# Expert weights dealt to the partitions in runs of two rows (or half a w_down row): 4 KB pieces in place of 2 KB in a Trainium2 decoder block

## The diff under test

The model width of an expert's up weights was dealt to the partitions so that one matmul step k took rows k*128 to k*128+127. Now partition p holds rows 16p to 16p+15, and a load brings two neighbouring rows of one matrix (4 KB in one piece) of four experts; w_up comes in one load and w_up_gate in the next. For w_down partition p holds rows 4p to 4p+3, and a piece is half a row (1024 columns, 4 KB), where it was 512 columns. The number of transfers and their size (1 MB) stay. The order of the rows in `normed`, in g_moe's copy and in the transpose of the activations is changed to match. TensorE waits for both transfers of a load before its first matmul, as each transfer now holds two whole experts' share. The down projection finishes two output blocks at a time, so that `combine_block` runs for blocks 0 and 1 in the second half and for 2 and 3 at the end. The first `gather` waits until all of `normed` is made.

```diff
--- before.py
+++ after.py
         normed = part(qkv_flat, 0, TT, D)
+        normed_rows = part(qkv_flat, 0, TT, KD, P)
...
-        up_d = [w[0].rearrange("(g e) (k p) n -> k g p e n", e=SIDE, p=P) for w in (w_up_gate, w_up)]
-        down_d = w_down[0].rearrange("(g e) (f u p) (b n) -> b f u g p e n", e=SIDE, u=2, p=P, n=BLK)
+        up_d = [w[0].rearrange("(g q e) (p j k) n -> j q g p e (k n)", q=2, e=SIDE // 2, p=P, k=PAIR)
+                for w in (w_up_gate, w_up)]
+        down_d = w_down[0].rearrange("(g q e) (p f) (c n) -> c f q g p e n", q=2, e=SIDE // 2, p=P, n=PAIR * BLK)
...
-                    return [w[n, ahead:][g] for w in up_d]
+                    return [up_d[1 - n % PAIR][n // PAIR, q, ahead:][g] for q in range(2)]
                 n -= KD
-                return [down_d[n // 2, n % 2, u, ahead:][g] for u in range(2)]
+                return [down_d[n // (FF // P), n % (FF // P), q, ahead:][g] for q in range(2)]
...
+                pool.dma_start(g_moe_rows[:], g_moe.rearrange("a (p k) -> (a p) k", p=P)).then_inc(route_in, 16)
...
-                def wait_half(n, q):
+                def wait_slot(n):
                     s = (n + RING) % MOE_RING
                     turns = m * MOE_TURNS + (n // MOE_RING + 1 + (TURN_MOE if s < RING else 0))
-                    pe.wait_ge(slot_full[s][q], turns * 16)
-                    return slot(s)[:, 4 * q:4 * q + 4]
+                    for q in range(2):
+                        pe.wait_ge(slot_full[s][q], turns * 16)
+                    return slots[s].rearrange("p (e k n) -> p e k n", e=SIDE, n=BLK)
...
-                    if q % 2 == 0:
-                        pe.wait_ge(normed_made, TT * (q // 2 + 1))
                     if q >= 2:
                         pe.wait_ge(xg_made, m * KH + q - 1)
                     for k in range(2):
                         for t in range(TT):
-                            mm = pe.matmul(bank[2 + q % 2][:, k * P:(k + 1) * P],
-                                           normed[:, t, (2 * q + k) * P:(2 * q + k + 1) * P],
+                            mm = pe.matmul(bank[2 + q % 2][:, k * P:(k + 1) * P], normed_rows[:, t, 2 * q + k],
                                            pick[:, 0, t], start=(t == 0), stop=(t == TT - 1))
                     mm.then_inc(gathered, 1)
 
                 pe.wait_ge(picks_made, m + 1)
                 pe.wait_ge(added, m * 2 * TT * 2 + 1)
+                pe.wait_ge(normed_made, TT * OUT_BLOCKS)
                 gather(0)
-                for k in range(KD):
-                    if k % 2 and k < KD - 1:
-                        gather(k // 2 + 1)
-                    if k == 12:
+                for n in range(KD):
+                    pair, w = n // PAIR, 1 - n % PAIR
+                    if n == 12:
                         pe.wait_ge(places_made, m + 1)
                         for t in range(TT):
                             mm = pe.transpose(bank[5][:, t * P:(t + 1) * P], pick[:, 1, t], ident[:])
                         mm.then_inc(place_turned, 1)
-                    if k % 2 == 0:
-                        pe.wait_ge(xg_made, m * KH + k // 2 + 1)
-                    for w in (1, 0):
-                        weights = wait_half(k, w)
+                    if w:
+                        pe.wait_ge(xg_made, m * KH + pair + 1)
+                    elif pair < KH - 1:
+                        gather(pair + 1)
+                    weights = wait_slot(n)
+                    for kk in range(PAIR):
+                        k = PAIR * pair + kk
                         for j in range(SIDE):
                             c = slice(j * SLOTS, (j + 1) * SLOTS)
-                            mm = pe.matmul(bank[w][c, :], xgT[:, k, c], weights[:, j],
+                            mm = pe.matmul(bank[w][c, :], xgT[:, k, c], weights[:, j, kk],
                                            start=(k == 0), stop=(k == KD - 1),
                                            tile_position=(0, j * SLOTS))
                     mm.then_inc(slots_used, 1)
                 pe.wait_ge(act_made, m + 1)
                 for f in range(FF // P):
-                    mm = pe.transpose(bank[4][:, f * P:(f + 1) * P], act_sb[:, 1, f * P:(f + 1) * P], ident[:])
+                    mm = pe.transpose(bank[4][:, f * P:(f + 1) * P],
+                                      act_sb[:, 1].rearrange("p (r f) -> p f r", f=FF // P)[:, f], ident[:])
                 mm.then_inc(act_turned, 1)
                 pe.wait_ge(actT_made, m + 1)
                 pe.wait_ge(placeT_made, m + 1)
                 for n in range(2 * OUT_BLOCKS):
-                    b = n // 2
-                    for u in (1, 0):
-                        weights = wait_half(KD + n, u)
-                        f = 2 * (n % 2) + u
+                    half, f = n // (FF // P), n % (FF // P)
+                    weights = wait_slot(KD + n)
+                    for b in range(PAIR):
                         for j in range(SIDE):
                             c = slice(j * SLOTS, (j + 1) * SLOTS)
-                            mm = pe.matmul(bank[4 + b][c, :], actT[:, f, c], weights[:, j],
-                                           start=(f == 1), stop=(f == FF // P - 2),
+                            mm = pe.matmul(bank[4 + PAIR * half + b][c, :], actT[:, f, c], weights[:, j, b],
+                                           start=(f == 0), stop=(f == FF // P - 1),
                                            tile_position=(0, j * SLOTS))
                     mm.then_inc(slots_used, 1)
-                    if b and n % 2 == 0:
-                        combine_block(b - 1)
-                combine_block(OUT_BLOCKS - 1)
+                    if half and f < PAIR:
+                        combine_block(f)
+                for b in range(PAIR, OUT_BLOCKS):
+                    combine_block(b)
...
-                    act.activation(normed[:, t, b * BLK:(b + 1) * BLK], x_cols[:, t, b], ACT.Copy,
-                                   scale=rstd[:, t:t + 1]).then_inc(normed_made, 1)
+                    rows = slice(b * BLK // KD, (b + 1) * BLK // KD)
+                    act.activation(normed_rows[:, t, :, rows], x_cols[:, t, b].rearrange("p (r k) -> p k r", k=KD),
+                                   ACT.Copy, scale=rstd[:, t:t + 1]).then_inc(normed_made, 1)
...
-                    if b % 2:
-                        act.wait_ge(slots_used, m * LOADS + (RING + USED_MOE + KD + 2 * (b + 1)))
-                        act.activation(y_sb[:, b * BLK:(b + 1) * BLK], bank[4 + b][:], ACT.Copy).then_inc(y_act, 1)
+                    if b % 2 == 0:
+                        act.wait_ge(slots_used, m * LOADS + (RING + USED_MOE + KD + 2 * (b + 2)))
+                        act.activation(y_sb[:, (b + 1) * BLK:(b + 2) * BLK], bank[5 + b][:], ACT.Copy).then_inc(y_act, 1)
...
-                                      g_moe_sb[:, 2 * q:2 * q + 2].unsqueeze(2).broadcast_to([P, 2, P]),
+                                      g_moe_rows[:, 2 * q:2 * q + 2].unsqueeze(2).broadcast_to([P, 2, P]),
...
-                        dve.wait_ge(slots_used, m * LOADS + (RING + USED_MOE + KD + 2 * (b + 1)))
+                        dve.wait_ge(slots_used, m * LOADS + (RING + USED_MOE + KD + 2 * (b + 2)))
                         dve.tensor_copy(y_sb[:, b * BLK:(b + 1) * BLK], bank[4 + b][:]).then_inc(y_dve, 1)
```

More of the change, by code:

```diff
@@ L180, in decoder_block @@
         g_moe_sb = sb("g_moe_sb", [P, KD])
+        g_moe_rows = sb("g_moe_rows", [P, KD])
         w_route = sb("w_route", [P, KD, NG + NE])
@@ L667, in _ @@
                     if n == 1 and half == 0:
-                        pe.wait_ge(route_in, 16 * 5)
+                        pe.wait_ge(route_in, 16 * 6)
                     if 0 < n < OUT_BLOCKS - 1 and half == 1:
@@ L849, in _ @@
                                ACT.Copy).then_inc(mixT_made, 1)
-            act.wait_ge(route_in, 16 * 5)
+            act.wait_ge(route_in, 16 * 6)
             for n in range(OUT_BLOCKS):
@@ L1084, in _ @@
                 if n == 0:
-                    dve.wait_ge(route_in, 16 * 5)
+                    dve.wait_ge(route_in, 16 * 6)
                 if n == OUT_BLOCKS - 1:
```

## The computation

```python
hn = rms_norm(x, g_moe[l]).reshape(t_tok, d)
# a token's group (top 1 of 4), then its 2 experts of the group's 8, with weights: combine[t, e]
acc = jnp.zeros((t_tok, d), f32)
for e in range(N_EXPERTS):            # 32; w_up_gate, w_up: (32, 2048, 512); w_down: (32, 512, 2048)
    y_e = (jax.nn.silu(hn @ w_up_gate[l, e]) * (hn @ w_up[l, e])) @ w_down[l, e]
    acc = acc + combine[:, e:e + 1] * y_e.astype(f32)
x = x + acc.reshape(b, s, d).astype(x.dtype)
return rms_norm(x, g_final)
```

## Baseline

| | before |
|---|---|
| median of 3 runs | 1926.03 us (1922.14 to 1926.17) |
| span of the profiled execution | 1927.8 us |
| TensorE busy, matmuls | 1537.4 us (80%) |
| VectorE / ScalarE busy | 242.9 us / 213.4 us |
| DMA, mean over the span | 273 GB/s, 526.22 MB in 266361 packets |
| chain that ended last, by engine | PE 45%, SPq 40%, DMA 11% |

### Profiler output for the unedited kernel

How to read it: one execution, slowest core, us unless ns; L and a number is a source line. 1 busy time by engine, 2 the same in 40 slices (tenths; PEclk the granted TensorE clock), 3 DMA queues, 4 the chain that set the end, 5 groups by cost and what they waited for, 6 DMA issues and landing times.

```text
span 1927.8 us, 15988 instructions
## 1 busy us (share of the span) xinstructions
PE 1537.4 (80%) x6021; PEld 590.1 (31%) x6021; DVE 242.9 (13%) x615; ACT 213.4 (11%) x436; POOL 35.6 (2%) x99
## 2 busy tenths in 40 slices
PE   5999999999999999988666666766666666666664
PEld 3444444454544444542121121121221211211211
DVE  2000000233332110020100100100100101001002
ACT  1000000223233000020100100101100001001001
POOL 1000000000000000000000000000000000000000
PEclk8999999999999999988677787877876877878877
DMA  8343434333333454639999999999999999999996
GB/s 264 139 168 137 170 135 171 134 131 131 131 131 131 148 201 174 228 144 375 338 376 377 364 387 386 364 386 369 371 387 356 371 385 352 383 381 350 387 385 223
DMA packets 266361, 526.22 MB, mean 273 GB/s; under 512 B 10608, under 2 KB 10912, under 8 KB 265952
## 3 DMA queue, kind: packets, MB, share of 16 engines
q1 hardware_dynamic: 263328, 524.32, 76.4%
q0 software_dynamic: 384, 1.37, 0.3%
q10 hardware_dynamic: 2624, 0.21, 0.1%
HBM read 523.77 MB, written 2.10 MB: 273 GB/s over the span
## 4 chain that ended last, share of the span: by engine, by line
PE 45%; SPq 40%; DMA 11%; issue 2%; DVE 1%; ACT 0%; DVEq 0%; ACTq 0%
SPq L328 40%; PE bank L536 29%; DMA ring<-in_w_up_gate 7%; PE bank L657 6%; PE bank L639 6%; DMA ring<-in_w_down 2%; PE bank L734 1%; DMA g_mix_sb<-in_g_mix 1%; DMA gates<-in_w_down 1%; DMA qkv<-in_w_up_gate 1%; PE bank L701 0%; PE bank L610 0%; PE bank L569 0%; PE bank L751 0%; PE bank L712 0%
## 5 line engine op out<-in xcount | busy, mean ns | idle before, releaser
L536 PE MATMUL bank<-ring,hT 128*128 128x512 f32 x1280 | 556.3, 593 | 15.5 <-DVE hT L951 15.5
L536 PEld LDWEIGHTS bank<-ring,hT 128*128 128x128 f32 x1280 | 241.8, 191 | 307.3 <-issue 306.9
L734 PE MATMUL bank<-ring,hT 128*32 128x512 f32 x1024 | 184.6, 809 | 114.8 <-DMA ring<-in_w_up_gate 61.6
L751 PE MATMUL bank<-ring,small_mem 128*32 128x512 f32 x512 | 85.3, 755 | 69.5 <-DMA ring<-in_w_down 69.5
L734 PE MATMUL bank<-gates,hT 128*32 128x512 f32 x512 | 81.7, 725 | 47.1 <-DMA gates<-in_w_up_gate 29.1
L657 PE MATMUL bank<-ring,hT 128*128 128x512 f32 x256 | 111.3, 593 | 0.7 <-ACT hT L848 0.7
L712 PEld LDWEIGHTS bank<-small_mem,qkv 128*128 128x128 f32 x512 | 83.3, 247 | 92.5 <-issue 92.5
L639 PE MATMUL bank<-ring,qkv 128*128 128x512 f32 x256 | 110.4, 592 | 0.0
L712 PE MATMUL bank<-small_mem,qkv 128*128 128x128 f32 x512 | 97.2, 348 | 15.9 <-DVEq L1177 15.9
L734 PE MATMUL bank<-qkv,hT 128*32 128x512 f32 x512 | 76.4, 704 | 34.3 <-DMA qkv<-in_w_up_gate 17.2
L701 PE MATMUL bank<-hT,small_mem 128*128 128x512 f32 x128 | 91.6, 854 | 5.8 <-ACT hT L893 5.8
(11 more groups left out here) (201 smaller groups left out, 591.9 us busy)
## 6 DMA issues: line engine op xcount, KB each, us to landing
ring<-in_w_up SPq DMA_DIRECT2D x64, 1024.0 KB, 14.2
ring<-in_w_up_gate SPq DMA_DIRECT2D x64, 1024.0 KB, 14.4
ring<-in_w_down SPq DMA_DIRECT2D x64, 1024.0 KB, 16.7
ring<-in_w_in SPq DMA_DIRECT2D x48, 1024.0 KB, 7.3
ring<-in_w_gate SPq DMA_DIRECT2D x32, 1024.0 KB, 6.6
qkv<-in_w_up SPq DMA_DIRECT2D x32, 1024.0 KB, 14.2
qkv<-in_w_up_gate SPq DMA_DIRECT2D x32, 1024.0 KB, 14.3
gates<-in_w_up SPq DMA_DIRECT2D x32, 1024.0 KB, 14.4
```

The source lines that it names most:

```text
L536: mm = pe.matmul(bank[2 * j + t][:], hT[:, KH * half + k, t * P:(t + 1) * P], slot(s)[:, k], start=(step == 0 and k == 4 * q), stop=(step ...
L734: mm = pe.matmul(bank[w][c, :], xgT[:, k, c], weights[:, j], start=(k == 0), stop=(k == KD - 1), tile_position=(0, j * SLOTS))
L751: mm = pe.matmul(bank[4 + b][c, :], actT[:, f, c], weights[:, j], start=(f == 1), stop=(f == FF // P - 2), tile_position=(0, j * SLOTS))
```

## Expected

The prediction took the expert stage to be bound by the DMA engines. From 1926 us it took 47 for the higher rate and added 5 at both ends, with the dips unchanged: 1884 us, range 1862 to 1916.

## Measured

Change in run time: -4.4%.

The kernel after the change takes 1838.84 us (median, 1837.59 to 1839.97), against 1926.1 us in the same comparison for the kernel before. The ratio is 0.9559, 95% interval 0.9542 to 0.9576, so the change makes the kernel 87 us, or 4.4%, faster. It lies outside the forecast range of 1862 to 1916 us, on the fast side.

What follows compares the result with a forecast made beforehand.

Steps and rivals of the forecast that it cites:

- The direction: Whole kernel: faster, from 1926 to 1884 us; chances 0.83 faster, 0.05 the same, 0.12 slower.
- the bound: Expert stage: bound by the DMA engines, busy throughout at 375 GB/s while matmuls fill 131 of 200 us.
- the dips: Expert stage, once per group near the w_down loads: DMA rate falls, about 39 us in all, left unchanged.
- The level: Expert stage's undisturbed DMA rate: 4 KB pieces raise 387 to 406 GB/s, 386 MB taking 47 us less.
- The rival: Expert stage: pieces 32 KB apart read at about 360 GB/s, kernel 1967 us; chance of slower 0.12.
- The ends: First gather waits for all normalised input, 1 to 3 us; last load and block combining add 3; together about 5.

## Looking back

### Why the prediction was wrong on the size

The forecast was 1884 us, with a range down to 1862; 1838.8 us was measured. The direction and the bound were right. The term that was mis-sized is the dips in the DMA rate: they were carried over unchanged at 39 us, and they went to zero. They came from the addresses that the old order of w_down's rows gave its pieces: with the row orders changed and nothing else in the loads, the time fell by 35 us and the rate was flat.

**The bound.** The forecast said that the expert stage waits for the DMA engines, so that only a higher rate brings time. It does: the rate is 410 GB/s from end to end after the change, and TensorE's matmuls still fill only 136 of 200 us. Two of the four runs had a mean granted clock of 0.92 where the other two had 0.87, and were only 2 us faster.

**The level.** A piece is a contiguous run of memory that goes to one partition. The forecast took the level for 4 KB pieces from a line through those of 2 KB and the 8 KB rows of x, found 410 GB/s, lowered it to 406 and booked 47 us. The level measured is 410 GB/s, worth about 56 us. The undisturbed stretches of both traces show it, first 1222 to 1302 us of the kernel before, then 1200 to 1280 us of the kernel after:

```profile
DMA packets 15553, 30.89 MB, mean 386 GB/s; under 512 B 472, under 2 KB 472, under 8 KB 15553
```

```profile
DMA packets 8499, 32.77 MB, mean 410 GB/s; under 512 B 499, under 2 KB 499, under 8 KB 8499
```

In 80 us 16 engines moved 15553 - 472 = 15081 pieces of 2 KB, 84.9 ns each, and then 8499 - 499 = 8000 of 4 KB, 160.0 ns each. If the time of a piece is a fixed part and a part in proportion to its bytes, the fixed part is 2 x 84.9 - 160.0 = 9.8 ns. The Trainium skill, "DMA: Bandwidth & Descriptors", section "Why small descriptors are slow (HBM only)", puts a fixed overhead of about 3 cycles on each packet beside 32 bytes per cycle; an estimate from it is (2 x 67) / 131, or 2.3% more rate from 2 to 4 KB. By that rule the direction agrees with these traces, but they show 6%, and the measurement decides. The same page, section "iDMA fabric — 4 AXI ports for 8 engines, asymmetric across TPBs", reports 408.7 GB/s for one stream of 1 MiB loads with 4 KiB rows, and the 410 GB/s here agree.

That the forecast's line met 410 GB/s so closely is in part luck: it called 423 to 437 GB/s the rate of x in most slices, but only four of the ten slices from 1.8 to 7.8 us lie there. The forecast also had DMA standing still from 861 to 870 us, where the trace has it idle from about 858 to 867; the bytes left to load, 386 MB, are the same.

**The dips.** The forecast named them and said that they might shrink or grow with the new addresses, but booked no change. This was the failed step, and it is most of the miss: 39 us of 45. The DMA rate sagged once per group while w_down was read, down to 201 GB/s over 2 us. Two rows of the kernel before, the window 1206 to 1208 us and the issue of eight w_down transfers around it:

```profile
1206.00:1208.00 2.00, 2.00 (x6) 0.84 (x3) 0.00 (x0) 0.00 (x0) 0.00 (x0) 0.50 0.91 201
1198.43 24.27 SPq L328 DMA_DIRECT2D ring<-in_w_down  x8
```

The cause is the old order of w_down's rows, in which neighbouring partitions' pieces of one transfer lay 8 KB apart. The change deals w_down's rows so that they lie 32 KB apart. With only the row orders changed and the pieces left at 2 KB, the kernel took 1890.95 us against 1925.73, and the rate was a flat 387 GB/s; with the 4 us that its start comes later, the dips had cost 39 us. With w_down's old row order put back under 4 KB pieces, it took 1870.09 us, 31 more than the 1838.84 of the full change, and the dips were back. With w_down's pieces 16 KB apart it took 1865.39 us. With the up weights dealt 8 KB apart in 2 KB pieces, where they had been 32 KB apart, 1890.95 us became 2171.42.

**The rival.** The strongest case for slower was that pieces 32 KB apart are read worse than the solid run that the up weights had been, 1967 us. With 2 KB pieces 32 KB apart the rate is 387 GB/s, that of the solid run. Distance does matter, but of those tried 8 and 16 KB are the costly ones and 32 KB is free.

**The ends.** The forecast added 5 us: 1 to 3 for a first gather that waits for all of `normed`, and 3 at the end. Measured are 4.2 and 3.4, together 7.6. The start came out later for another reason than the forecast's. The wait by itself would have cost nothing: before the change the last write of `normed` began at 858.1 us and took 0.7, and the first gather began at 859.14. The writes became slower with their new order, 1140 ns each in place of 706, which is 3.5 us over the eight of them; the rest was there when the first of them began, at 852.5 us in place of 851.7. The end, from the landing of the last weights to the end of the span, took 22.7 us where it had taken 19.3, as forecast: the last load is used only when both transfers are in, and two output blocks are combined after it.

**The sum.** The measured time is the forecast's with three terms corrected: 1884 - 39 (dips) - 9 (410 and not 406 GB/s) + 3 (ends) = 1839 us, against 1838.8 measured. By runs, the row orders alone bring 35 us (with the later start already paid) and doubling the pieces on top of them 52 us (with the longer end already paid).

What stays open: the traces show the DMA engines as busy in the dips (a share of 0.91 at 201 GB/s), and no run shows what they wait for. The distance between pieces and the span of memory that one transfer touches changed together in every run, as 128 pieces of an expert at 8, 16 or 32 KB cover 1, 2 or 4 MB. Nor was it tried why the up weights lose so much more per byte at 8 KB than w_down; two matrices are read at the same offset there. For the level, pieces of 4 KB always came with transfers that hold two experts in place of four, so that the size of the pieces was not tried by itself; all 2 KB weights that came without dips did so at 387 GB/s and all of 4 KB at 410, in either row order.

### What to carry to other kernels

When a stage runs at the rate of the DMA engines, look at two things apart: the level in its undisturbed stretches, which went with the size of the pieces (387 GB/s at 2 KB, 410 at 4 KB), and the sags below it, which here came from the addresses of the pieces: how far apart those of neighbouring partitions lie, or the span that they cover. The matmul's inner dimension can be dealt to partitions in any order, so long as both operands agree, and dealing it in runs of rows changes piece size and distance for the price of one reordered copy. Before accepting a layout, measure it: up weights 8 KB apart cost 280 us where 32 KB apart cost nothing, at the same number of pieces and bytes. A wait that is added to a kernel costs only what it ends after the waits that were there; look in the trace for the one that ends last. A sag that sits at the same phase in every round is a term of its own in a forecast and belongs in the range on both sides.

### What the runs showed of the hardware that was not expected

- The DMA rate depends on where the pieces of a transfer lie, and not in one direction: up weights in 2 KB pieces came at 387 GB/s with the pieces adjacent, at about 270 GB/s on average 8 KB apart, and at 387 GB/s again 32 KB apart. For w_down in 4 KB pieces, 8 KB apart cost 31 us, 16 KB apart 27 us, against 32 KB apart.
- A piece costs an estimated 9.8 ns beyond its bytes, in a stream that is never short of work (84.9 ns for 2 KB, 160.0 ns for 4 KB).
- ScalarE pays for the order of its operands: the copy of a 128x512 block into `normed` took 706 ns with both sides in order and 1140 ns when it read with a step of 16 elements and wrote runs of 32. With a step of 4 and runs of 128, as the kernel with the up weights 8 KB apart has it, it took 1186 ns, so longer runs on the written side did not help. All are medians of 8:

```profile
L880 ACT ACTIVATE qkv<-x_tok,rstd x8: 706/706/722, 851.7 to 858.1; 128x512 f32<-128x512 f32 x8
```

```profile
L887 ACT ACTIVATE qkv<-x_tok,rstd x8: 1132/1140/1157, 852.5 to 861.9; 128x512 f32<-128x512 f32 x8
```

```profile
L882 ACT ACTIVATE qkv<-x_tok,rstd x8: 1182/1186/1201, 852.9 to 862.6; 128x512 f32<-128x512 f32 x8
```
